# Decoder layer of a hybrid attention/gMLP/MoE block: other buffers for h2, a bf16 spatial bias, x1^T copied by ScalarE, denominators one step later

## What was changed

1. h2 of block b is written to `XN[b]`, so that the four blocks have four buffers; it waits for the transposes of the normed x and for its own store of the stage before. The Square of the stage's end still writes to `PN`, now named `SQ`.
2. The spatial product begins with one product over the bank's 512 columns: ones (3 rows) by `BS3`, the bias split into three bf16 parts on three rows, which the setup makes with 12 small operations of VectorE. The four products by `WT` are added to it.
3. Both halves of x1^T are copied by ScalarE.
4. VectorE does the denominator of t-1 between the bias sum and the row maximum of t, and copies the transposed probabilities last; TensorE's `weighted` comes a step sooner (t-2).
5. `norm_squares` is put after steps 2 and 3, `norm_scale` after steps 6 and 7.

```diff
+        SQ = [PN[i][:, :, :].rearrange("p h k -> p (h k)") for i in range(2)]
...
+            for i in range(3):
+                st.up(e.tensor_copy(out=BS3[:, :], in_=BSR[:, :]))
+                e.wait_ge(st.sem, st.n)
+                st.up(e.tensor_copy(out=BSP[i][:, :], in_=BS3[:, :]))
+                e.wait_ge(st.sem, st.n)
+                st.up(e.tensor_tensor(out=BSR[:, :], in0=BSR[:, :], in1=BSP[i][:, :], op=ALU.subtract))
+                e.wait_ge(st.sem, st.n)
+            st.up(e.tensor_scalar(BSP[0][:, :], BSP[0][:, :], IDF[0:3, 0:1], None, ALU.mult))
+            e.wait_ge(st.sem, st.n)
+            st.up(e.scalar_tensor_tensor(out=BSP[0][:, :], in0=BSP[1][:, :], scalar=IDF[0:3, 1:2], in1=BSP[0][:, :],
+                                         op0=ALU.mult, op1=ALU.add))
+            e.wait_ge(st.sem, st.n)
+            e.scalar_tensor_tensor(out=BS3[:, :], in0=BSP[2][:, :], scalar=IDF[0:3, 2:3], in1=BSP[0][:, :],
+                                   op0=ALU.mult, op1=ALU.add)
...
+                e.matmul(out=bk[:, :], lhsT=ONEB[0:3, :], rhs=BS3[:, :], start=True, stop=False)
                 for g in range(4):
                     gs = slice(g * 128, (g + 1) * 128)
-                    e.matmul(out=bk[:, gs], lhsT=VN[b % 2][:, gs], rhs=WT[:, g, :], start=True, stop=False)
-                    mm = e.matmul(out=bk[:, gs], lhsT=ONEF[0:1, 0:128], rhs=BS[0:1, gs], start=False, stop=True)
+                    mm = e.matmul(out=bk[:, gs], lhsT=VN[b % 2][:, gs], rhs=WT[:, g, :], start=False, stop=(g == 3))
                 mm.then_inc(summed(s, f"sp{b}")[0], 1)
...
-                    if t >= 3:
-                        weighted(s, t - 3)
-                weighted(s, 7)
+                    if t >= 2:
+                        weighted(s, t - 2)
...
                     if t < 8:
-                        bias_max(s, t)
+                        bias(s, t)
+                    if 1 <= t < 9:
+                        denominator(s, t - 1)
+                    if t < 8:
+                        row_max(s, t)
+                    if t >= 4 and t % 2 == 0:
+                        ya(s, (t - 4) // 2)
                     if t >= 2:
                         pt_copy(s, t - 2)
-                    if t < 8:
-                        denominator(s, t)
-                    if t == 2 and s + 1 < NST:
+                    if t == 4 and s + 1 < NST:
                         mean_square_1(s + 1)
-                    if t >= 4 and t % 2 == 0:
-                        ya(s, (t - 4) // 2)
                 ya(s, 3)
...
-            def x1t_a(s, b):
+            def x1t(s, b):
                 n = 4 * s + b
-                e.wait_ge(sem("x1_transposed"), 2 * n + 1)
-                if b > 0:
-                    e.wait_ge(sem("router_summed"), n)
-                else:
-                    e.wait_ge(sem("mt_made"), 8 * s + 8)
-                e.activation(out=X1T[:, 0:512], in_=banks[4][:, :], func=AF.Copy).then_inc(sem("x1t_a_copied"), 1)
+                for hf in range(2):
+                    e.wait_ge(sem("x1_transposed"), 2 * n + 1 + hf)
+                    if hf == 0:
+                        if b > 0:
+                            e.wait_ge(sem("router_summed"), n)
+                        else:
+                            e.wait_ge(sem("mt_made"), 8 * s + 8)
+                    e.activation(out=X1T[:, hf * 512:(hf + 1) * 512], in_=banks[4 + hf][:, :],
+                                 func=AF.Copy).then_inc(sem("x1t_copied"), 1)
...
-                        if t < 2:
-                            norm_squares(s + 1, (2 * t, 2 * t + 1))
-                        if t in (3, 4):
-                            norm_scale(s + 1, (2 * t - 6, 2 * t - 5))
+                        if t in (2, 3):
+                            norm_squares(s + 1, (2 * t - 4, 2 * t - 3))
+                        if t in (6, 7):
+                            norm_scale(s + 1, (2 * t - 12, 2 * t - 11))
...
+                    if s > 1:
+
+                        e.wait_ge(sem("h2_stored%d" % b), 16 * (s - 1))
...
             def h2(s, b):
                 n = 4 * s + b
                 e.wait_ge(sem("h2_scaled"), n + 1)
-                if b >= 2:
-                    e.wait_ge(sem("h2_stored%d" % (b % 2)), 16 * (n // 2))
-                    e.wait_ge(sem("x1_squared"), n + 1)
-                else:
-                    e.wait_ge(sem("x1_squared"), 4 * s + 4)
-                e.tensor_tensor(out=H2B[b % 2], in0=H2F[b % 2], in1=SH2[:, :], op=ALU.add).then_inc(sem("h2_made"), 1)
+                e.wait_ge(sem("x_transposed"), 4 * min(s + 2, NST))
+                if s > 0:
+                    e.wait_ge(sem("h2_stored%d" % b), 16 * s)
+                e.tensor_tensor(out=XN[b][:, :], in0=H2F[b % 2], in1=SH2[:, :], op=ALU.add).then_inc(sem("h2_made"), 1)
...
-                    e.wait_ge(sem("h2_stored%d" % (t % 2)), 16 * 2 * s)
+                    e.wait_ge(sem("x1_squared"), 4 * s)
...
             def store_h2(s, b):
                 n = 4 * s + b
                 e.wait_ge(sem("h2_made"), n + 1)
-                e.dma_start(out=h2_d[n * 128:(n + 1) * 128, :], in_=H2B[b % 2]).then_inc(sem("h2_stored%d" % (b % 2)), 16)
+                e.dma_start(out=h2_d[n * 128:(n + 1) * 128, :], in_=XN[b][:, :]).then_inc(sem("h2_stored%d" % b), 16)
```

More of the change, by code:

```diff
@@ L191, in build_nc @@
         SHT = s0("sht", [128, 8, 128], F32)
+        BSR = s0("bsr", [3, 512], F32)
+        BSP = [s0(f"bsp{i}", [3, 512], F32) for i in range(3)]
         WOS = [s0(f"wos{i}", [128, 2, 1024], F32) for i in range(2)]
@@ L399, in build_nc @@
         H2F = [SX[i][:, :, :].rearrange("p h k -> p (h k)") for i in range(2)]
-        H2B = [PN[i][:, :, :].rearrange("p h k -> p (h k)") for i in range(2)]
+        SQ = [PN[i][:, :, :].rearrange("p h k -> p (h k)") for i in range(2)]
         SSQ1, RS1, MS1 = SM[:, 0:4], SM[:, 4:8], SM[:, 8:12]
@@ L637, in layer_tensor @@
                         scores(s, t)
-                    before, after = ((1, 1), (1, 1), (1, 1), (1, 1), (1, 1), (1, 1), (1, 0), (1, 0), (1, 0), (1, 0))[t]
+                    before, after = GATES_AT[t]
                     for _ in range(before):
@@ L763, in bias_max, with row_max @@
                 r.then_inc(sem("scores_biased"), 1)
+            def row_max(s, t):
+                hp, lo, k = t % 2, first_key(s, t), 8 * s + t
+                m4, nm4, sd4, sum4, den4, rec4 = att_small(t)
                 e.wait_ge(sem("scores_biased"), k + 1)
+                if k >= 2:
+                    e.wait_ge(sem("shift_made"), 2 * (k - 1))
                 e.tensor_reduce(out=m4, in_=SX[t % 2][:, :, lo:256], axis=AX.X, op=ALU.max).then_inc(sem("row_max"), 1)
@@ L979, in square_2 @@
                     e.wait_ge(sem("probs_transposed"), 8 * s + 8)
-                e.activation(out=H2B[b % 2], in_=XR[b][:, :], func=AF.Square,
+                e.activation(out=SQ[b % 2], in_=XR[b][:, :], func=AF.Square,
                              accum_out=SSQ2[:, b:b + 1]).then_inc(sem("x1_squared"), 1)
@@ L993, in layer_scalar @@
                 if s > 0:
-                    x1t_a(r, 0)
+                    x1t(r, 0)
                 gelu_u(s, 0)
@@ L1003, in layer_scalar @@
                 if s > 0:
-                    x1t_a(r, 2)
-                    x1t_a(r, 3)
+                    x1t(r, 2)
+                    x1t(r, 3)
                 gates = [f"{g}{c}" for c in range(8) for g in ("ga", "gb")]
                 for t in range(10):
-                    before, after = ((1, 1), (1, 1), (1, 1), (1, 1), (1, 1), (1, 1), (1, 0), (1, 0), (1, 0), (1, 0))[t]
+                    before, after = GATES_AT[t]
                     for _ in range(before):
@@ L1113, in layer_gpsimd @@
                     scale_probs(s, t)
-                    if t == 1 and s + 1 < NST:
+                    if t == 3 and s + 1 < NST:
                         rstd_1(s + 1)
@@ L1181, in layer_sync @@
                 e.wait_ge(sem("x1_stored%d" % b), 16 * NST)
-            for k in range(2):
-                e.wait_ge(sem("h2_stored%d" % k), 16 * 2 * NST)
+            for b in range(4):
+                e.wait_ge(sem("h2_stored%d" % b), 16 * NST)
         with nc.Block() as blk:
```

43 lines of the change are left out of this document (14 added, 29 removed).

## The computation

```python
def layer(x, c):                       # x (4096, 1024) of one sequence
    sh1, sc1, g1, sh2, sc2, g2 = split(silu(c) @ w_ada + b_ada)
    h = rms_norm(x, norm1_g) * (1 + sc1) + sh1
    q, k, v, gu, gv, ga, gb = split(h @ w_in)
    y_a = sliding_window_attention(q, k, v, positions, sinks, rel_bias)
    #   s = q k^T * scale + bias, masked to the block and the one before
    #   m = max(max(s), sink);  p = exp(s - m) / (sum exp(s - m) + exp(sink - m));  y_a = p v
    y_b = spatial_gating(gelu(gu), gelu(gv))
    #   u * (tril(W_s) @ layer_norm(v) + b_s), chunks of 128 tokens, 4 channel groups
    merged = sigmoid(ga) * (y_a @ p_a) + sigmoid(gb) * (y_b @ p_b)
    x1 = x + g1 * (merged @ w_o)
    h2 = rms_norm(x1, norm2_g) * (1 + sc2) + sh2
    x2 = x1 + g2 * hierarchical_moe(h2)   # router logits of h2, 2 of 32 experts per token
    return rms_norm(x2, final_g)
```

## Where the time went without the edit

| | us |
|---|---|
| median of 3 runs (2473.85 to 2499.13) | 2478.03 |
| the profiled execution | 2452.87 |
| its span on the slowest core, 7 (others 2424.6 to 2450.9) | 2451.3 |
| stages 1 to 7 begin (first `ht`) at | 310.7, 468.1, 630.7, 794.0, 956.3, 1118.7, 1282.4 |
| TensorE busy, share of the span | 1645.4, 67% |
| VectorE, ScalarE, GpSimd busy | 1147.0, 573.5, 948.1 |
| TensorE's mean granted clock on core 7, share of full speed | 0.832 |

### Its profile

One profiled execution on the slowest core, in us unless ns is written; L12 is line 12 of the kernel. 1 busy time (PEld: TensorE's weight loads), 2 busy tenths in 40 slices (PEclk: granted clock), 3 DMA queues, 4 the chain that ended last, 5 costly groups with the idle time before them and its releaser, 6 DMA issues. The chain is left out here.

```text
span 2451.3 us, 31172 instructions; the slowest of 8 cores (2424.6 to 2451.3 us)
## 1 busy us (share of the span) xinstructions
PE 1645.4 (67%) x9247; PEld 838.2 (34%) x9247; DVE 1147.0 (47%) x2117; ACT 573.5 (23%) x1239; POOL 948.1 (39%) x884
## 2 busy tenths in 40 slices
PE   1307797895878968959679780027999998999100
PEld 0104353452433524525335350013444444444000
DVE  6773554644536446345364546002343333343577
ACT  0003424214123242141232410001222222222222
POOL 1202351432514414325144231752444444453575
PEclk9658988988978889879788975568999999999655
DMA  9986996695684967966849750069757999876798
GB/s 184 176 162 114 125 142 121 145 131 120 117 124 94 151 110 135 133 119 122 120 95 157 127 103 2 1 188 282 232 178 240 250 297 270 259 260 172 234 316 294
DMA packets 98680, 404.57 MB, mean 165 GB/s; under 512 B 30739, under 2 KB 31443, under 8 KB 85972
## 3 DMA queue, kind: packets, MB, share of 16 engines
q0 software_dynamic: 53648, 275.54, 57.3%
q1 hardware_dynamic: 44868, 127.02, 17.0%
HBM read 649.88 MB, written 168.46 MB: 334 GB/s over the span
## 5 line engine op out<-in xcount | busy, mean ns | idle before, releaser
L446 PE MATMUL bank<-ht,win 128*128 128x512 bf16 x1600 | 432.8, 424 | 0.0
L1449 PE MATMUL bank<-wgu,xtt 128*128 128x512 bf16 x768 | 299.8, 390 | 41.8 <-DMA wgu<-wgub,idxw 34.2
L1451 PE MATMUL bank<-wgu,xtt 128*128 128x512 bf16 x768 | 299.0, 389 | 0.0
L1081 POOL TENSOR_TENSOR pn<-sx,small 128x1024 bf16<-128x1024 f32 (+1 forms) x64 | 119.3, 1864 | 463.6 <-DVE small L786 454.3
L446 PEld LDWEIGHTS bank<-ht,win 128*128 128x128 bf16 x1600 | 162.1, 107 | 212.7 <-issue 86.5
L1424 POOL DMA_INDIRECT wd<-wdnb,idxw x96 | 94.8, 988 | 292.6 <-PE bank L1473 280.2
L1496 DVE TENSOR_TENSOR act<-sg,bank 128x512 bf16<-128x512 f32 x96 | 66.0, 687 | 271.1 <-ACT sg L1522 204.3
L1473 PE MATMUL bank<-wd,actt 128*128 128x512 bf16 x768 | 185.8, 386 | 2.6 <-DVE actt L1505 2.6
L1522 ACT ACTIVATE sg<-bank 128x512 f32<-128x512 f32 x96 | 57.3, 597 | 472.9 <-PE bank L1451 427.2
L964 ACT ACTIVATE sx<-sx,small 128x256 f32<-128x256 f32 (+1 forms) x256 | 125.9, 493 | 132.6 <-DVE small L774 132.5
L1514 DVE TENSOR_TENSOR yo<-bank,g2c 128x512 bf16<-128x512 f32 x192 | 128.1, 689 | 28.3 <-PE bank L1473 25.9
(11 more groups left out here) (212 smaller groups left out, 2879.2 us busy)
## 6 DMA issues: line engine op xcount, KB each, us to landing
wgub<-w_gu POOLq DMA_DIRECT2D x32, 2048.0 KB, 18.5
xr<-x SPq DMA_DIRECT2D x64, 512.0 KB, 28.9
wdnb<-w_dn POOLq DMA_DIRECT2D x32, 1024.0 KB, 28.1
yss<-yo SPq DMA_DIRECT2D x96, 256.0 KB
x1s<-xr SPq DMA_DIRECT2D x32, 512.0 KB, 17.0
x<-x1s SPq DMA_DIRECT2D x32, 512.0 KB, 15.3
out<-y SPq DMA_DIRECT2D x32, 512.0 KB, 11.3
wad<-w_ada POOLq DMA_DIRECT2D x24, 512.0 KB, 21.2
```

Of the source, the lines that this page charges most:

```text
L446: mm = e.matmul(out=bk[:, :], lhsT=WIN[:, kc, col:col + 128], rhs=HT[:, kc, :], start=(kc == 0), stop=(kc == 7))
L1081: e.tensor_tensor(out=PN[t % 2][:, :, lo:256], in0=SX[t % 2][:, :, lo:256], in1=bc(rec4.unsqueeze(2), [128, 4, 256 - lo]), op=ALU.mult).th ...
L1449: e.matmul(out=banks[gb_][:, :], lhsT=XTt[i % 2][:, c, :], rhs=WGU[lane][:, 0, c, :], start=(c == 0), stop=(c == 7))
L1451: mm = e.matmul(out=banks[ub_][:, :], lhsT=XTt[i % 2][:, c, :], rhs=WGU[lane][:, 1, c, :], start=(c == 0), stop=(c == 7))
```

## Measured

Faster: a run takes 4.6% less time than it did.

The changed kernel takes 2372.9 us (median of four runs, 2362.6 to 2403.2) where the kernel before took 2488.6 in the same comparison: ratio 0.954, 95% interval 0.945 to 0.963. That is 116 us, 4.6% less; forecast were 128 us, 5.2%. The profiled execution took 2370.3 us.

A forecast was written before the change was run, and what follows sets the result against it. A middle stage was taken as bound by the first load of x, behind a DMA backlog. 92 (six stages) + 14 (stage 0) + 21 (stage 7) + 2.5 - 1.4 = 128 us: median 2478 becomes 2350, own range 2325 to 2375, wider 2300 to 2405.

The forecast's parts named there:

- L unmoved: Middle stages: L, the landing of the first load of x, for which the Squares wait, does not move.
- Rival 1: Middle stages: the landing follows the cast, L comes 8.4 us sooner, 50 us more gain, 2300; chance 0.14.
- rival 3: The change does not bite: L comes later by as much as is gained behind it, 2478 within 1%; chance 0.07.
- Steps moved ahead of L: Stages 1 to 6: steps 0, 1, 2 instead of step 0 ahead of x's landing; merge 15.3 us sooner a stage.
- The ring of VectorE and TensorE: Attention steps: copy, weighted, scores, bias, denominator and row maximum in line, 5.4 and 6.1 us a step.
- The first step behind L: Middle stages: after x's landing, step 3's exponentials start at 1.5 us and step 4's at 6.6 us.
- Stage 0: First stage, without a stall: 14 us gained, 6.8 from the attention ring and 7.4 from the spatial bias.
- Stage 7: Last stage, without a stall: 21 us gained, from attention 7.5, spatial bias 7.4, router wait 4.7, half clock 1.6.
- h2 in XN: h2's four buffers: nothing within stages on the slowest core, 2.5 us behind the last; core 3 some 20 in stage 1.
- Setup: Before the layer: 12 small VectorE operations of some 4.4 us, of which 1.4 us stays.
- The second load: Middle stages: x's second loads, issued later, land before the residual sum; no wait, 5 to 10 us to spare.
- rivals 2 and 4: Second load of x: 2, late, some 8 us a middle stage, 2398, chance 0.19; 4, under two casts, 2518, chance 0.05.

The follow-up runs named there:

- the four kernels with one edit undone: Changed kernel with the Squares, VectorE's order, the f32 bias products or h2's buffers put back, one each; layer's end 1441, 1384, 1406, 1380 us.
- the Squares back: Changed kernel with Squares at steps 0, 1 and scalings at 3, 4 again in all stages; ratio 0.967 to the kernel before.
- the Squares alone: Kernel before with only the Squares moved to steps 2, 3, scalings to 6, 7, and the small operations between; ratio 0.986.
- the f32 bias: Changed kernel with the spatial bias again as four one-row f32 products a block, without the setup's splitting; ratio 0.947 to the kernel before.
- stage 0's fourth cast late: Changed kernel with stage 0's fourth expert-weight cast issued two small GpSimd operations later; ratio 0.967 to the kernel before.

## Looking back

### Why the prediction came out as it did

- **The sum**: 2373 for 2350, nearer than its terms. The profiled executions, on which the working rests, took 2370 for 2325: 52 us are missing in core 7's layer, 17 came back behind the layer through nothing in the change, and the slowest core is another, 10 us longer. That the runs miss by 23 us and not by 45 is luck: the execution profiled before lay 25 us under the median that was forecast from, the one profiled after 3 us under its own.
- **L unmoved**: held, 93.3 after and 93.1 before, mean of eight cores. It is the term on which all of a middle stage rests, and the four kernels with one edit undone have it within 3 us. Rival 1, an earlier L, and rival 3, a later one, are out with it.
- **Steps moved ahead of L**: held. The rest behind L shrank by 13.0 us, for 15.3 forecast, and with the Squares back 12.4 of them are gone (11.6 of the stage).
- **The ring of VectorE and TensorE**: here the sum failed. The row maximum of 1.9 us in it takes 2.57 in the new order (852.13 to 854.70 on core 1), as its second operation stands beside GpSimd's product. That makes the ring 6.1 and 6.8 us, not 5.4 and 6.1, and the measured steps (7.0, 6.0 and 6.6 between the exponentials of steps 4 to 7, core 1) are little shorter than those of before (6.4 and 6.8 in turn on that core). The Trainium skill, SBUF — State Buffer, section SBUF: two separate sides, states that a VectorE operation with two SBUF inputs and a GpSimd operation that reads SBUF hold one shared pair of ports in turn, each for its whole instruction. The trace agrees (0.80 us, ending with GpSimd's operation, in place of 0.16), and the sum had no term for it. No run took the product away; that it is the cause rests on the 440 ends that coincide and on the old order, where the same operation stands clear of the product and takes 0.16 on every core. The forecast's own doubt, 6.4 a step and 14 us, was the right size.
- **The first step behind L** came late as well: step 4's exponentials at L + 9.8 for 6.6, since step 3's start at L + 3.9 for 1.5 (the second Square waits 1.2 for its own block and runs 1.1) and the slow maximum follows; 3 us a stage.
- **Stage 0**: -11.3 for -14. By the runs: bias 8.6 (7.4 forecast), order 5.0 (6.8); the two overlap, as together they are more than the whole.
- **Stage 7**: -22.6 for -23.5, right only as a sum. Undone one at a time: order 1.4 in place of 7.5, bias 10.8 in place of 7.4, h2's buffers 15 in place of 2.5.
- **h2 in XN**: "worth nothing on the slowest core" held only as long as nothing else was changed. Core 1, which did wait before, had stage 1 30 us shorter (177.0 to 146.6), of the 15 and the some 20 foretold. With the stages shorter, their absence makes new waits: with the Squares alone they lengthen stages 1 to 3 on three cores, with all the rest only stage 7.
- **Setup**: 12 operations took 9.4 us, not 4.4 (0.41 to 1.39 each, 512 columns wide, costed by a row of four columns); the start moved by 3.8 on core 7, but by 2.0 on the mean core, and with the f32 bias 1.4 of it comes back, the size forecast.
- **The second load**: the step that cost most. "5 to 10 us to spare" was worked out for a middle stage, where it holds (issued at 864 to 872 in stage 4 of core 1, landed after 6 to 10 us). Stage 0 wasn't worked out: its casts follow each other by 39 us while one takes 45, and the loads fall beside both, with 60 to 64 us for the 27 of the sum, the mechanism of rivals 2 and 4 in one stage of eight. The trace of before had 37 to 43 us for them in that stage. Stage 1 of core 7 is 36 us longer than forecast for it, and core 3, expected to drop out, stays the slowest. Landing these loads in time was not enough to get that back (the mean stage 1 fell from 168.3 to 164.6 us with stage 0's fourth cast late): the step missed the backlog of stage 0, of which the late load is one form.
- **That the spatial bias and x1^T are worth nothing in the middle stages**: by the f32 bias 3 us a stage, small but not nil. A spatial product takes 0.55 us (0.48 forecast), 957.59 to 958.14:

```profile
957.59 0.39 PE L493 MATMUL bank<-bs,oneb 3*128 3x512 bf16 x1
957.91 0.40 PE L496 MATMUL bank<-wt,vn 128*128 128x128 bf16 x4
958.14 1.89 PE L478 MATMUL bank<-win,ht 128*128 128x512 bf16 x8
```

The router's wait for VectorE is gone (2.3 us once, for ScalarE's copy); x1^T on ScalarE was not undone by itself, so its own share stays open. Open too is by what rule the engines share a backlog: the stores of h2 that landed one in 34 us beside casts show that SP's queue is not held until they are through, and no run varied the sizes.

### What to carry to other kernels

When a shared resource is filled to three quarters, an edit that shortens a stage shortens the time in which its transfers must be done: work out the first and the last stage by themselves, by the spacing of the big transfers against their own duration. Moving such a transfer moves the wait; sending it at a time in which the engines are idle took it away (some 21 us a stage), with one thing to look for: what waits there for the queue to drain, or stands behind it. And before an order is changed on VectorE, look at what GpSimd does at the new place.

### What the hardware showed beyond what was expected

- A two-input VectorE operation of four columns lasts 0.80 us in place of 0.16 when a GpSimd product of 1.89 us is under way, and ends with it; on the eight cores it did so in all 440 cases in which it was held; the reduction ahead of it, with one input, keeps its 1.22 us beside the same product.
- Two loads of the same 0.5 MB, issued at 260 and 265 us on one core, took 51.6 and 77.5 us: the next cast went out at 306, the first landed at 312, the second only at 342.
- Six casts of 3 MB took 180 us with no other engine of the core at work, and the end of a program part waited for all of GpSimd's queue.
- Beside casts that kept the DMA engines busy all the time (share 1.00, 1262 to 1440 us, core 6), four stores of 256 KB in SP's queue landed one in 34 us (core 7): slowed, but not held until the casts were through.
